# Layer 0's end and norms: order of taps, z projection, table loads and bulk copies

## The edit

The copies are halved (176 of about 1 MB, 16 runs each instead of 32; in layer 1 one ahead of the tile loads of a step and one behind), and in the output projection the six copies that went with the last load go with the fourth. VectorE takes five even taps of the last chunk first and then alternates. The z projection of chunk 6 goes ahead of the last `conv_sums`. Both Sqrt tables are loaded before the sums are there. Ahead of the first reciprocal one chunk is centered instead of three; in the end norm ScalarE squares the mean from PSUM.

```diff
-COPIES = [... for g, n in ((2, 8), (1, 2), (0, 1)) for piece in range(n) for b in range(NB)]
+PIECES = (1, 4, 17)
+COPIES = [(g, b, piece) for g in (2, 1, 0) for piece in range(PIECES[g]) for b in range(NB)]
-COPIES_OUT = (1, 1, 1, 1, 1, 1, 0, 6)
+COPIES_OUT = (1, 1, 1, 6, 0, 1, 1, 1)
-COPY_ROWS = (120, 252, 255)
-COPY_RUNS = (16, 32, 32)
+COPY_ROWS = (120, 126, 120)
+COPY_RUNS = (16, 16, 16)
+LAST_EVEN = 5
+LAST_ORDER = list(range(0, 2 * LAST_EVEN, 2))
+LAST_ORDER += [i for at in range(LAST_DVE_TAPS - LAST_EVEN) for i in (2 * at + 1, 2 * (at + LAST_EVEN)) if i < LAST_DVE_TAPS]
@@ SyncE, layer 0
-                    copy_next(COPIES_CONV[3 * j + i])
+                    copy_next(2 * COPIES_CONV[3 * j + i])
-                copy_next(COPIES_OUT[m])
+                copy_next(2 * COPIES_OUT[m])
@@ SyncE, load_group (layer 1)
                     load_unit(N_IN1 + hg * U_HG + m + LAND, m % LAND)
+                    copy_next((COPIES_FIRST if first else COPIES_HG)[m])
                     if not first:
                         load_tiles((hg - 1) * TILES_HG + STEP_AT[m] + RING)
...
                     copy_next((COPIES_FIRST if first else COPIES_HG)[m])
@@ TensorE
             conv_sums(KC - 2)
+            for j in range(LATE_Z, KC - 1):      # LATE_Z = KC - 2
+                conv_unit(Z_AT[j])
             conv_sums(KC - 1)
-            conv_unit(Z_AT[KC - 2])
             conv_unit(Z_AT[KC - 1])
@@ ScalarE, norm of the convolution
-            conv_square(KC - 1)
+            for j in range(LATE_Z, KC - 1):
+                z_silu(j)
+            conv_square(KC - 1)
+            load_table(ACT.Sqrt)
             act.wait_ge(conv_sum, 1)
             act.activation(neg_mean[:, NS:NT], C[:, 0:SEQ], ACT.Copy, scale=-1.0 / D).then_inc(conv_mean, 1)
-            load_table(ACT.Sqrt)
...
             load_table(ACT.Silu)
-            z_silu(KC - 2)
@@ ScalarE, end norm
+            load_table(ACT.Sqrt)
             out_square(7)
-            load_table(ACT.Sqrt)
             act.wait_ge(out_sum, 1)
+            act.activation(rstd[:, :], tok(2), ACT.Square, scale=1.0 / D).then_inc(out_var, 1)
             act.activation(neg_mean[:, :], tok(2), ACT.Copy, scale=-1.0 / D).then_inc(out_mean, 1)
@@ VectorE, taps
-                for i in range(lo_, hi_):
+                for at in range(lo_, hi_):
+                    i = at if j < KC - 1 else LAST_ORDER[at]
@@ VectorE, norm of the convolution
-            for k in range(3):
-                conv_center(k)
+            conv_center(0)
             dve.wait_ge(conv_std, 1)
             dve.reciprocal(rstd[:, :], std[:, :]).then_inc(conv_rstd, 1)
             conv_scale(0)
+            conv_center(1)
             conv_scale(1)
+            conv_center(2)
@@ VectorE, end norm
-            dve.wait_ge(out_mean, 1)
-            dve.tensor_tensor(rstd[:, :], neg_mean[:, :], neg_mean[:, :], ALU.mult).then_inc(out_var, 1)
-            take_mean(0)
             dve.wait_ge(out_var, 1)
             dve.wait_ge(out_sqsum, 1)
             dve.scalar_tensor_tensor(out=std[:, :], in0=tok(3), scalar=1.0 / D, in1=rstd[:, :], ...)
+            dve.wait_ge(out_mean, 1)
+            take_mean(0)
             take_mean(1)
```

More of the change, by code:

```diff
@@ L74 @@
 STEP_AT = [sum(STEPS[:m]) for m in range(U_HG + 1)]
-COPIES = [(g, b, piece) for g, n in ((2, 8), (1, 2), (0, 1)) for piece in range(n) for b in range(NB)]
+PIECES = (1, 4, 17)
+COPIES = [(g, b, piece) for g in (2, 1, 0) for piece in range(PIECES[g]) for b in range(NB)]
 COPIES_CONV = (0, 0, 1) + (1,) * 9 + (1, 1, 2) * 3 + (2, 1, 1)
-COPIES_OUT = (1, 1, 1, 1, 1, 1, 0, 6)
+COPIES_OUT = (1, 1, 1, 6, 0, 1, 1, 1)
 COPIES_FIRST = (1, 1, 1, 0) + (1,) * 13 + (1, 0, 0)
@@ L111 @@
 LAST_DVE_TAPS = W - LAST_PE_TAPS
+LAST_EVEN = 5
+LAST_ORDER = list(range(0, 2 * LAST_EVEN, 2))
+LAST_ORDER += [i for at in range(LAST_DVE_TAPS - LAST_EVEN) for i in (2 * at + 1, 2 * (at + LAST_EVEN)) if i < LAST_DVE_TAPS]
 CONV_TAPS = (KC - 1) * DVE_TAPS + LAST_DVE_TAPS
+LATE_Z = KC - 2
 CONV_UNITS = [(kind, j - (kind == "z")) for j in range(KC) for kind in ("gate", "value", "z")
-              if kind != "z" or 0 < j < KC - 1] + [("z", KC - 2), ("z", KC - 1)]
+              if kind != "z" or 0 < j <= LATE_Z] + [("z", j) for j in range(LATE_Z, KC)]
 UNIT_IDS = [3 * j + ("gate", "value", "z").index(kind) for kind, j in CONV_UNITS] + list(range(U_IN0, UNITS))
@@ L497, in _ @@
             sp.dma_start(o["yT"][:, :, 0:NS], ys[:, :, :]).then_inc(y_stored, 16)
-            sp.wait_ge(copied, 16 * NB * (1 + 2 + 8))
+            sp.wait_ge(copied, 16 * NB * sum(PIECES))
             for g in range(NG):
@@ L536, in released @@
                     pe.wait_ge(u_done, 2 * j + 2)
+                elif j < LATE_Z:
+                    pe.wait_ge(z_done, j + 1)
                 else:
-                    pe.wait_ge(z_done, j + 1)
+                    pe.wait_ge(silu_done, j + 1)
             def conv_unit(p):
@@ L596, in _ @@
                 conv_unit(VALUE_AT[j])
-                if 0 < j < KC - 1:
+                if 0 < j <= LATE_Z:
                     conv_unit(Z_AT[j - 1])
@@ L1070, in load_table @@
                 act.activation(warm[:, :], vec[:, 0, V_EPS:V_EPS + 1], func)
-            act.wait_ge(z_done, KC - 2)
-            for k in range(KC - 2):
+            act.wait_ge(z_done, LATE_Z)
+            for k in range(LATE_Z):
                 act.activation(zs[:, k, :], zs[:, k, :], ACT.Silu).then_inc(silu_done, 1)
-            conv_square(KC - 1)
             def z_silu(j):
@@ L1325, in taps @@
                     dve.wait_ge(u_done, 2 * j + 2)
-                for i in range(lo_, hi_):
-                    w, q = (PE_TAPS if j < KC - 1 else LAST_PE_TAPS) + i, j * DVE_TAPS + i
+                for at in range(lo_, hi_):
+                    i = at if j < KC - 1 else LAST_ORDER[at]
+                    w, q = (PE_TAPS if j < KC - 1 else LAST_PE_TAPS) + i, j * DVE_TAPS + at
                     x, acc = u_in[:, j, w:w + SEQ], odd_sum[:, j % 2, :] if i % 2 else res[:, j, NS:NT]
@@ L1337, in taps @@
                     else:
-                        dve.wait_ge(conv, q - 1)
+                        dve.wait_ge(conv, q - 1 if j < KC - 1 else j * DVE_TAPS + LAST_ORDER.index(i - 2) + 1)
                         onto = acc
@@ L1374, in _ @@
             for j in range(KC):
-                nxt = [GATE_AT[j + 1], VALUE_AT[j + 1]] if j < KC - 1 else [Z_AT[KC - 2], Z_AT[KC - 1]]
-                if j < KC - 2:
+                nxt = [GATE_AT[j + 1], VALUE_AT[j + 1]] if j < KC - 1 else Z_AT[LATE_Z:]
+                if j < LATE_Z:
                     nxt.append(Z_AT[j])
```

## The computation

```python
def layer_norm(x, g, b):
    mu = jnp.mean(x, axis=-1, keepdims=True)
    var = jnp.mean(jnp.square(x - mu), axis=-1, keepdims=True)
    return (x - mu) * lax.rsqrt(var + LN_EPS) * g + b

def conv_mixer(x, buf, w_in, dw_w, dw_b, ln_g, ln_b, w_out):     # layer 0
    a, gl, z = jnp.split(x @ w_in, 3, axis=-1)
    u = a * jax.nn.sigmoid(gl)
    u_all = jnp.concatenate([buf, u], axis=1)
    c = depthwise_causal_conv(u_all, dw_w)                       # 31 taps
    c = layer_norm(c + dw_b, ln_g, ln_b)
    y = jax.nn.silu(c) * jax.nn.silu(z)
    return y @ w_out, u_all[:, -30:]
# every layer: x = layer_norm(ALPHA * x + mixer(x), norm_g, norm_b)
# layer 1: x @ w_in -> q, k, v of three groups and z; attention over cache + new rows
# further outputs: the last 128, 512 and 2048 rows of each cache with the new rows (8 batches)
```

## Where the time went without the edit

| | |
|---|---|
| median of 3 runs | 1224.28 us (1224.07 to 1230.81) |
| profiled execution, its own time | 1224.84 us |
| span of its profile | 1223.0 us |
| mean granted TensorE clock | 0.975 |
| busy share: TensorE matmul / VectorE / ScalarE / GpSimd | 93% / 45% / 35% / 17% |
| DMA moved | 372.92 MB, mean 305 GB/s |
| chain that ended last | PE 79%, DMA 9%, DVE 7%, ACT 2% |
| of it, line by line | DMA `ring<-k_tiles` 5%, DMA `landing<-w_units` 4% |
| HBM to HBM copies | 64 of 2040 KB, 16 of 2016 KB, 8 of 960 KB |

### Its profile

The page is one execution under the profiler, slowest core; times in us unless marked ns, Lnnn a source line. Parts: engine busy times, 40 slices in busy tenths (PEclk is TensorE's granted clock), DMA queues, the critical chain, the costliest instruction groups (busy, mean ns, idle before and its releaser), DMA issues.

```text
span 1223.0 us, 25979 instructions
## 1 busy us (share of the span) xinstructions
PE 1139.6 (93%) x11200; PEld 1004.1 (82%) x11200; DVE 556.2 (45%) x1517; ACT 427.5 (35%) x883; POOL 212.3 (17%) x96
## 2 busy tenths in 40 slices
PE   7999999599689999999999999999999999967996
PEld 6878886399589998998888999888899888856656
DVE  4898999789621204234211632410614410363324
ACT  6465445643343334233223332321422422411122
POOL 0000000000033232232122222132223122222200
PEclk9999999799899999999999999999999999989997
DMA  9989999819979996899889599998599858638662
GB/s 372 333 329 316 366 364 358 304 64 373 338 286 375 397 378 215 300 354 388 300 329 394 200 369 359 356 335 335 215 356 369 302 209 298 236 139 315 251 226 95
DMA packets 67682, 372.92 MB, mean 305 GB/s; under 512 B 11632, under 2 KB 14576, under 8 KB 64880
## 3 DMA queue, kind: packets, MB, share of 16 engines
q1 hardware_dynamic: 67568, 371.27, 82.4%
HBM read 353.61 MB, written 192.21 MB: 446 GB/s over the span
## 4 chain that ended last, share of the span: by engine, by line
PE 79%; DMA 9%; DVE 7%; ACT 2%; issue 1%; SPq 0%; POOL 0%; DVEq 0%; ACTq 0%
PE pairA L517 11%; PE pairB L517 11%; PE pairA L518 9%; PE pairB L518 8%; DMA ring<-k_tiles 5%; DMA landing<-w_units 4%; PE pairC L719 4%; PE pairC L560 4%; PE pairA L527 3%; PE pairB L527 3%; PE pairA L528 3%; PE pairB L528 2%; PE pairA L903 2%; PE pairC L672 2%; PE pairB L903 2%
## 5 line engine op out<-in xcount | busy, mean ns | idle before, releaser
L1261 POOL TENSOR_TENSOR w_lo<-landing,w_hi 128x1024 fp32r<-128x1024 f32 x84 | 200.6, 2388 | 912.6 <-ACT w_hi L981 574.3
L981 ACT ACTIVATE w_hi<-landing 128x1024 fp32r<-128x1024 f32 x82 | 86.6, 1056 | 393.9 <-PE pairB L518 203.9
L1620 DVE COPY v_nat<-pairA 128x512 f32<-128x512 f32 x12 | 8.3, 692 | 234.6 <-PE pairA L787 234.6
L517 PE MATMUL pairA<-act_hi,w_hi 128*128 128x320 f32 x304 | 98.2, 323 | 0.0
L517 PE MATMUL pairB<-act_hi,w_hi 128*128 128x320 f32 x304 | 98.1, 323 | 0.0
L517 PE MATMUL pairA<-act_lo,w_hi 128*128 128x320 f32 x304 | 94.8, 312 | 0.0
L517 PE MATMUL pairB<-act_lo,w_hi 128*128 128x320 f32 x304 | 94.8, 312 | 0.0
L517 PE MATMUL pairA<-act_hi,w_lo 128*128 128x320 f32 x304 | 94.7, 312 | 0.0
L517 PE MATMUL pairB<-act_hi,w_lo 128*128 128x320 f32 x304 | 94.7, 312 | 0.0
L518 PE MATMUL pairB<-act_hi,w_lo 128*128 128x256 f32 x304 | 85.5, 281 | 0.0
L518 PE MATMUL pairA<-act_lo,w_hi 128*128 128x256 f32 x304 | 85.4, 281 | 0.0
(11 more groups left out here) (424 smaller groups left out, 2876.5 us busy)
## 6 DMA issues: line engine op xcount, KB each, us to landing
kept<-cache SPq DMA_DIRECT2D x64, 2040.0 KB, 15.9
landing<-w_units SPq DMA_DIRECT2D x120, 512.0 KB, 9.5
ring<-k_tiles SPq DMA_DIRECT2D x104, 512.0 KB, 6.5
ring<-v_tiles SPq DMA_DIRECT2D x104, 512.0 KB, 6.1
kept<-cache SPq DMA_DIRECT2D x16, 2016.0 KB, 11.9
kept<-cache SPq DMA_DIRECT2D x8, 960.0 KB, 8.6
kv_new<-kT SPq DMA_DIRECT2D x24, 288.0 KB, 7.2
kv_new<-vT SPq DMA_DIRECT2D x24, 288.0 KB, 6.9
```

Source lines behind the costliest of these rows:

```text
L517: pe.matmul(tok(s, 0, SPLIT), lhs, x[:, k, 0:SPLIT], start=first, stop=last)
L981: act.activation(w_hi[:, m % 2, :], landing[:, m % LAND, :], ACT.Copy).then_inc(hi_done, 1)
L1261: return pool.tensor_tensor(dst, src, hi.bitcast(F32), ALU.subtract)
```

## Expected

TensorE sets the pace (93% busy), but waits around layer 0's two norms for VectorE and ScalarE chains. Terms 4.5 + 2 + 4 = 10.5 us, put at 11, gave 1213 us, range 1205 to 1221.

## Timing with the edit

The edit saved 1.3% of the run time.

The changed kernel takes 1210.11 us (median of 4 runs, 1209.41 to 1212.61) against 1226.57 us for the kernel before in its runs beside it. The ratio is 0.9869 with a 95% interval of 0.9843 to 0.9895, so 13 to 19 us faster. The two profiled executions differ less: spans of 1223.0 and 1210.8 us, own times of 1224.84 and 1212.61 us.

What follows compares the result with a forecast made beforehand.

Steps and rivals of the forecast that it cites:

- the halving: Later attention stages: time lost on tile loads, half a copy now ahead of the tiles; counted zero, give or take 6 us.
- End of the convolution: Layer 0's conv end into the first norm: taps, z projection, table load and centering, less a clock charge; together about 4.5 us.
- five even taps: Conv end, merged last chunk: they fill VectorE's 3.6 us wait for TensorE's taps; about 2.5 us come off.
- Two centerings fewer: Ahead of the first norm's reciprocal: one centering instead of three is worth 0.3 us.
- the table load off the chain: Conv end: the load (1.28 us, 0.2 us for its dummy) goes behind other work, worth 1.5 us.
- the gating loop: Conv end: z projection in TensorE's idle time frees this loop from a late z, some 1 us.
- The 5 us idle ahead of the output projection: TensorE will idle about 5 us there and may restart at the lower clock, charged with 1 us.
- End norm: Layer 0's second norm: a table load and the square of the mean go aside, 2 us.
- The six copies: Output projection: moved to the fourth load, they fall where DMA share is 0.01; the weight load comes in time, 4 us.
- The feared case: Half copy ahead of tiles adds 2.8 us at some ten tile waits: 1240 us; slower by over 1% had chance 0.06.

Runs made afterwards that it cites:

- the copies alone: The kernel before with halved copies and the six moved to the fourth load, the computation in its old order: 1213.89 us against 1226.07 us, ratio 0.9902.

## Afterwards

### Why the forecast of 1213 us held, and where its sum was wrong

The main cause is the halving of the copies, and in layer 1 the place of the halves: one ahead of the tile loads, one behind. Put whole again, with all else changed, the kernel took 1222.42 us, a ratio to before of 0.9965 against 0.9869. Halving alone gave 0.9916, the new order of the computation alone 0.9978 with an interval that includes 1. The forecast of 1213 us within 1205 to 1221 us was met by 1210.11 us, but it counted nothing for the halving and 10.5 us for the rest. That rest, run with the copies left whole, gave 4 us (ratio 0.9965, interval 0.9938 to 0.9993), so the number was met in good part by luck: what the forecast left at zero made up for what it had too high. Of its chances, 0.49 went to a change within 1% and 0.45 to one faster by more; it came out 1.3% faster.

**End of the convolution: 4.5 us forecast (its terms add up to 4.3), 5.3 us measured.** The reciprocal of the first norm starts at 237.26 instead of 242.54 us. The last chunk is merged 2.8 us earlier (forecast 2.5), since five even taps fill VectorE's 3.6 us wait. Two centerings fewer ahead of the reciprocal gave 1.1 us, not 0.3, as they had stood in its way longer than the square root. The remaining 1.4 us lie between the merge and the last mean: 4.6 us before, 3.2 after.

The 1.5 us forecast for the table load off the chain are not what made these 1.4 us. Before, the load and its dummy ended at 238.72 us, but TensorE's sum of the squares, at half clock, ended at 238.71 us, and both are needed. With the new order of the computation alone the table was loaded as early, TensorE summed at half clock again, and the stretch took 4.6 us as before: the move won nothing by itself. In the changed kernel TensorE began the sums at full clock (1.00 up to 232 us, 0.50 from 233 us), which with the table out of the way gave the 1.4 us. Faster sums alone would not have: with the copies alone they ended at 238.21 us, but the dummy of the table load, still on the chain, at 238.84 us, and the reciprocal was no earlier (242.53 us). TensorE had idled about the same ahead of the sums, 3.7 us in the changed kernel and 3.9 us with the new order alone, so why its clock held longer there stays open.

From the reciprocal on the output projection is fed at the old pace: its last chunk's high part comes 5.35 us earlier (266.89 for 272.24 us), so the z projection in TensorE's idle time gave next to nothing of the 1 us forecast for the gating loop. The 5 us idle ahead of the output projection came as forecast (4.98 us, then a clock of 0.75 from 248 to 252 us); it cost this chain nothing.

The Trainium skill ("ScalarE: Activation LUTs", "What ACT_TABLE_LOAD costs") has about 1283 ns for a table load and about as much again for a drain. The traces agree with the first (1.28 us) and show no second: before, the load began at 237.23 us, right behind the mean that ended at 237.21, and its dummy at 238.52.

**A new wait that was not forecast: 1.9 us.** Twelve half copies stand since 234.75 us ahead of the next weight loads. One issued at 269.53 us was used at 281.21 us, and the conversion that VectorE's centering needs is behind it in ScalarE's order. The lead of 5.3 us is 3.4 us at the first centering of the end norm (286.03 for 289.43 us). With the six copies back at the last load, the time from the first reciprocal to this centering was 46.8 us, as before (46.9), and 48.8 us in the changed kernel. The move had been taken as free since the DMA engines idled there.

**End norm: 2 us forecast, 0.4 us measured.** From the last square to the reciprocal it is 5.31 instead of 5.71 us (304.23 to 309.54, 307.62 to 313.33). The square of the mean did leave VectorE, but then VectorE waited 1.1 us for TensorE's sum of the squares, and two centerings instead of one stood ahead of the reciprocal. Of two inputs only the one that had been read as last was made faster.

**The six copies: 4 us forecast, 5.0 us measured for all copy changes at this place.** The lead grows from 3.8 us (first chunk split, 315.84 for 319.63 us) to 8.8 us at layer 1's first table load (343.83 for 352.65). ScalarE's 9.1 us wait for the weight load is gone. With the six put back and halving kept, the load came at 346.56 us, 2.7 us later, of which 1.3 us had stood at the first reciprocal already; so the move itself is worth some 1.4 us net, with the new wait in it. The times cannot tell that much (0.9894 against 0.9869, overlapping).

The load had been issued at 285.33 us and landed at 334.5 us; eight copies of 2 MB had gone into its queue since 274.88 us. The Trainium skill ("DMA: Bandwidth & Descriptors", "Two DMAs through the same engine are not ordered") says that in one queue of one DMA engine descriptors start in order; these numbers agree.

**Halving: zero give or take 6 us forecast.** This is the step that failed. Of 12.2 us between the profiled spans, 4.3 came in the middle of layer 1, which takes 466.5 instead of 470.8 us; TensorE's waits for key tiles there (4.3 us in all, up to 1.4 us each) are gone. With the copies whole and all else changed the middle took 473.0 us, and with both halves behind the tiles 475.4 us and the kernel 1218.40 us (0.9929). A share of halving also lies ahead of layer 1: whole copies cost 4.3 us by its first table load, halving alone won 3.7 us there. Of the 4.3 us, 2.3 stand at the first reciprocal (239.60 for 237.26 us) and 1.4 come from there to the first centering of the end norm (50.2 for 48.8 us), where the load behind the moved copies is waited for. Why the first part comes was not isolated. The feared case, more tile waits through a half copy ahead of the tiles, was the opposite of what happens: it takes 1 MB out from in front of the tile that is needed next.

**Sum.** At layer 1's first table load 8.8 us were won where 10.5 were forecast (5.3 - 1.9 + 0.4 + 5.0). Then came 4.3 us in the middle, and the rest of the span gave back 0.9. The times show some 4 us more than the profiles (16.5 against 12.2 us); the kernel before also spreads more, 1220.6 to 1232.5 us in 19 runs, where the changed one spans 3.2 us in 4. That whole copies cause this spread was not tested, though the kernel with them put back spread over 13 us in 10 runs, the one with the new order of the computation alone over 20 us in 10, and the four others with halved copies over 3 to 6 us in 4 runs each.

**The norms' own worth stays open.** Alone they won 3.35 us by layer 1 and lost all of it in code that is the same: 1.5 us where the clock fell to 0.57 behind a wait that is as long in both kernels (1.9 us), and 6.3 us in the middle, where a tile wait grew from 1.4 to 2.6 us and the granted clock fell to 0.66 behind it. Both are of one execution each. On top of the copy changes they won 2.1 us by layer 1 (343.83 for 345.89 us), and the times (0.9869 against 0.9902) overlap.

### What to carry to other kernels

In one DMA queue the worth of a bulk copy's place is read from the tile that is needed next: count the bytes issued ahead of it, and cut the copies so that part of them can go out one step earlier, ahead of the loads with slack. Small tile waits can cost more than their sum when the clock falls behind them: with both halves behind the tiles, 5.8 us of waits in the middle of layer 1 went with 8.9 us. And before a chain is shortened, list each input of the instruction at its end: the gain stops at the second latest.

### What the runs showed of the hardware

- A wait of 2.6 us of TensorE stood in a window with a clock of 0.91, and the next had 0.66; behind one of 1.4 us it was 1.00, and with both halves behind the tiles, behind one of 1.8 us, 0.59.
- The same wait need not have the same effect: all eight profiles have one of 1.9 us for z at the start of layer 1. In three of them (the computation alone, the copies whole, the halving alone) the next four microseconds show a clock of 0.57, 0.64 and 0.60, and these three are 1.5 us longer up to the middle (186.5 against 185.0 us); in the other five they show 1.00. What decides it was not found.
- Issuing four tile loads took SyncE 1.94 us in the changed kernel and 3.51 us before, at the same point; more bytes stood ahead of them before, which may be the cause; nothing isolated it.
- Idle DMA engines are not free room: the 12 MB put into the gap from 255 to 275 us filled it (share 1.00) and delayed the loads behind it to 281 us.
